# Band attention: the scores take two pairs of banks in turn, the turned exponentials one pair

**Trace summary.** One profiled execution on the slowest core, in us unless ns is written; L12 is line 12 of the kernel. 1 busy time (PEld: TensorE's weight loads), 2 busy tenths in 40 slices (PEclk: granted clock), 3 DMA queues, 4 the chain that ended last, 5 costly groups with the idle time before them and its releaser, 6 DMA issues. The chain is left out here.

```text
span 3980.1 us, 42772 instructions
## 1 busy us (share of the span) xinstructions
PE 3569.4 (90%) x17428; PEld 2892.1 (73%) x17428; DVE 1755.8 (44%) x2581; ACT 1067.7 (27%) x1818; POOL 498.4 (13%) x578
## 2 busy tenths in 40 slices
PE   7955779899999998999999799999969976679997
PEld 6843458688888876888888688788859864367776
DVE  2266544444444457444444432110127755533333
ACT  3211342211111113111111132221126654322222
POOL 0046300000000001000000012000115620001111
PEclk9966989899999999999999999999979985589998
DMA  3100022511111123111111223332234322332110
GB/s 124 38 6 13 6 90 96 177 56 48 48 48 48 48 81 125 48 48 48 48 48 38 77 99 141 107 116 90 78 112 117 96 68 80 101 123 69 52 69 22
DMA packets 217956, 293.20 MB, mean 74 GB/s; under 512 B 29056, under 2 KB 158872, under 8 KB 215680
## 3 DMA queue, kind: packets, MB, share of 16 engines
q1 hardware_dynamic: 205264, 249.36, 20.6%
q0 software_dynamic: 10192, 32.71, 2.1%
q10 hardware_dynamic: 2304, 8.39, 0.5%
HBM read 226.13 MB, written 66.25 MB: 73 GB/s over the span
## 5 line engine op out<-in xcount | busy, mean ns | idle before, releaser
L120 PE MATMUL bank<-n_hi,gate_up_lo 128*128 128x512 f32 x1408 | 548.0, 389 | 0.2 <-DVE n_lo L143 0.2
L121 PE MATMUL bank<-n_lo,gate_up_hi 128*128 128x512 f32 x1408 | 548.0, 389 | 0.0
L122 PE MATMUL bank<-n_hi,gate_up_hi 128*128 128x512 f32 x1408 | 548.0, 389 | 0.0
L1344 DVE TENSOR_TENSOR ff_acc<-ff_acc,bank 128x1024 f32<-128x1024 f32 x352 | 418.2, 1217 | 28.8 <-PE bank L122 5.2
L1332 DVE TENSOR_TENSOR ff<-silu,bank 128x512 f32<-128x512 f32 x88 | 60.5, 687 | 624.2 <-PE bank L122 610.9
L120 PEld LDWEIGHTS bank<-n_hi,gate_up_lo 128*128 128x128 f32 x1408 | 264.3, 188 | 55.2 <-issue 0.4
L121 PEld LDWEIGHTS bank<-n_lo,gate_up_hi 128*128 128x128 f32 x1408 | 264.3, 188 | 54.9
L122 PEld LDWEIGHTS bank<-n_hi,gate_up_hi 128*128 128x128 f32 x1408 | 264.4, 188 | 54.8
L120 PE MATMUL bank<-down_hi,ff_lo 128*128 128x512 f32 x704 | 277.2, 394 | 17.0 <-DVE ff_acc L1344 8.5
L121 PE MATMUL bank<-down_lo,ff_hi 128*128 128x512 f32 x704 | 276.0, 392 | 0.0
L122 PE MATMUL bank<-down_hi,ff_hi 128*128 128x512 f32 x704 | 275.8, 392 | 0.0
(11 more groups left out here) (355 smaller groups left out, 7205.9 us busy)
## 6 DMA issues: line engine op xcount, KB each, us to landing
pw_stage<-in_w_in SPq DMA_DIRECT2D x56, 512.0 KB, 4.3
ff_stage<-in_w_gate SPq DMA_DIRECT2D x44, 512.0 KB, 4.0
ff_stage<-in_w_up SPq DMA_DIRECT2D x44, 512.0 KB, 5.3
ff_stage<-in_w_down SPq DMA_DIRECT2D x44, 512.0 KB, 3.5
x_ring<-in_x SPq DMA_DIRECT2D x16, 512.0 KB, 3.4
x_res<-in_x SPq DMA_DIRECT2D x16, 512.0 KB, 3.4
h<-x_res ACTq DMA_DIRECT2D x16, 512.0 KB, 2.6
z<-h SPq DMA_DIRECT2D x16, 512.0 KB, 4.0
```

Source lines behind the costliest of these rows:

```text
L120: e.matmul(out, lhs[1], rhs[0], start=first, stop=False)
L121: e.matmul(out, lhs[0], rhs[1], start=False, stop=False)
L122: return e.matmul(out, lhs[0], rhs[0], start=False, stop=last)
L1344: e.tensor_tensor(both, both, banks[pair][:, :, :], ALU.add).then_inc(*added.up())
```

**Starting point.**

| what | us |
|---|---|
| time, median of 3 runs | 3981.41 (3966.19 to 3986.78) |
| the profiled execution, its own time | 3981.85 |
| its span | 3980.1 |
| PE busy in the span | 3569.4 (90%) |
| first and last start of a score reduction (L1862), 128 of them | 2961.4 and 3241.0 |
| PE busy in 3000 to 3100 and in 3100 to 3200, of 100 each, granted clock 1.00 | 95.41 and 94.11 |
| DVE busy in the same stretches | 74.93 and 74.70 |
| ACT busy in the same stretches | 67.41 and 67.14 |
| one instruction at five blocks: bias and row extreme (L1862, DVE) | 0.820 |
| exponentials (L1763, ACT) | 0.827 |
| high part (L1772, ACT) | 0.707 |
| low part (L143, DVE) | 0.813 |
| value product of one block, one part (L1922, PE) | 0.28, overlapped |

**Task.**

```python
def one_chunk(args):
    c, q_blk = args
    start = c * CHUNK
    k_blk = lax.dynamic_slice_in_dim(k_pad, start, BAND, axis=2)
    v_blk = lax.dynamic_slice_in_dim(v_pad, start, BAND, axis=2)
    sc = jnp.einsum('bhqd,bhkd->bhqk', q_blk, k_blk).astype(jnp.float32) * scale + bias
    valid = (start - left + kj) >= 0
    sc = jnp.where(valid, sc, -1e30)
    pr = jax.nn.softmax(sc, axis=-1)
    return jnp.einsum('bhqk,bhkd->bhqd', pr.astype(v_blk.dtype), v_blk)
```

**Patch.** The scores of unit `u` go to pair `u % 2` instead of always pair 0, so PE waits for the reduction of unit `u - 2` and not of `u - 1`. The transposes of every unit go to pair 2, so PE waits for the low part of unit `m - 1` and not of `m - 2` before the transposes of `m`. No instruction is added or removed.

```diff
 # scalar
-                    e.activation(ET_hi[:, m % 3, 0:W], joined(banks[1 + m % 2], W),
+                    e.activation(ET_hi[:, m % 3, 0:W], joined(banks[2], W),
                                  ACT.Copy).then_inc(*ET_high.up())
 # vector
-                    low_part(e, ET_lo[:, m % 3, 0:W], joined(banks[1 + m % 2], W),
+                    low_part(e, ET_lo[:, m % 3, 0:W], joined(banks[2], W),
                              ET_hi[:, m % 3, 0:W]).then_inc(*ET_low.up())
...
-                        S[:, u % 3, 0:W], joined(banks[0], W), bias[:, h, BAND_W - W:BAND_W], 1.0,
+                        S[:, u % 3, 0:W], joined(banks[u % 2], W), bias[:, h, BAND_W - W:BAND_W], 1.0,
 # tensor
-                    if u:
-                        e.wait_ge(*maxed(u))
+                    if u >= 2:
+                        e.wait_ge(*maxed(u - 1))
...
-                            done = e.matmul(banks[0][:, x // W5, 0:w],
+                            done = e.matmul(banks[u % 2][:, x // W5, 0:w],
                                             q_st[:, i, qt * P:(qt + 1) * P], kk[:, i, ks],
                                             start=part == 0, stop=part == 1)
                     done.then_inc(*scored.up())
                 if 2 <= u < n_units + 2:
                     m = u - 2
-                    nk, pb = geometry(m)[2], banks[1 + m % 2]
+                    nk, pb = geometry(m)[2], banks[2]
                     e.wait_ge(*exped(m + 1))
-                    if m >= 2:
-                        e.wait_ge(*ET_low(m - 1))
+                    if m >= 1:
+                        e.wait_ge(*ET_low(m))
```

**Predicted.** PE was taken to bound the attention, busy 95 of 100 us. Full-turn groups cost 24 us and heads' starts 22, removed waits included: 46 us in all, giving 4027 us, 1.2% slower, range 4008 to 4055.

**After the run.** The kernel now needs 2.1% more time.

The changed kernel takes 4061.95 us (median of 4 runs, 4056.45 to 4075.38) against 3981.49 us before: ratio 1.0212, 95% interval 1.019 to 1.0235. It is slower by 2.1%; 1.2% was forecast.

What follows compares the result with a forecast made beforehand.

Steps and rivals of the forecast that it cites:

- the ring: Attention: with one pair, transposes wait until the previous unit's high then low part is read out; 2.39 us against PE's 2.33.
- a turn that finishes a group: Attention: DVE's sum and scaling come ahead of the low part, so this turn takes about 3.66 us, against 2.81 before.
- ordinary five-block turn: Attention: transposes, high part, low part and a hand-off of about 0.06 us take 2.39 us, against 2.33 before.
- the short units: Each head's start, with the full units behind: cheap for PE before, now carrying ring and finish; 2.7 us per head, 22 in all.
- 24 groups of four full turns: Attention: each group takes 10.8 us (3 x 2.39 + 3.66) against 9.8 before, costing 24 us in all.
- its last argument: Attention, upward risk: more idle time on PE could lower its granted clock; no size given.
- the likeliest case: Whole kernel: slower by over 0.5%, chance 0.88, with 4027 us predicted, 1.2% slower.
- the removed wait: Attention: PE's wait for the score reduction goes, 9.6 us in 200, some 13 us over the 280 us stage.
- The way to the other side: Attention: ACT and DVE close up, the ring fits under PE's 2.33 us, time is 3968 us; no separate chance given.

**Why the direction was right and the size was wrong.**

**The main cause.** Giving the turned exponentials one pair of PSUM banks instead of two ties each unit's transposes to the low part of the unit before. The stretch of the attention from the first to the last score reduction grew from 279.6 to 361.0 us, and with the scores put back on one pair, so that only the transposes' pair was taken away, it still took 360.6. The changed kernel's 81.4 us split in three, by the same stretch in runs that took one part away (one trace each):

| term | how it is worked out | us |
|---|---|---|
| the ring without a group's finish, net of what the finish cost before | 293.5 (group finish moved out of the ring) less 279.6 (before) | 13.9 |
| the group's finish inside the ring | 325.0 (filler matmuls, clock held) less 293.5 | 31.5 |
| the granted clock, 0.85 on average in the stretch | 361.0 (as changed) less 325.0 | 36.0 |

The first term is a net one: before, a turn that finishes a group already took 2.81 us where an ordinary one took 2.33, and no run moved the finish there. So 13.9 us is not the price of the ring alone, and the first two terms are shown only as these differences.

**The ring at full clock was sized rightly in sum.** The prediction had 2.39 us for an ordinary five-block turn and 3.66 us for one that finishes a group, and summed that, with an estimate for the short units, to 46 us. Measured were 2.48 and 3.54 us, and 45.4 us in all with the clock held at 1.00. That the sum met within 1 us is in part luck: at the measured turns its 24 groups of four full turns come to 28 us (3 x 2.48 + 3.54 = 10.98 against 9.8 before) where it had 24, which leaves 17 us for the heads' starts, for which it had put an estimate of 22. The ordinary turn was a little long because the hand-off from DVE to the transposes' first matmul took 0.15 us (the low part ended at 3083.99, the matmul started at 3084.14) and not the 0.06 assumed; the group's turn was a little short because the scaling took 0.42 us in it, and 0.63 us in the turn that the forecast was read from.

**The step that failed: the clock was named and left out of the sum.** The prediction said in its last argument that more idle time on PE could lower its granted clock, gave it no price, and kept it out of the likeliest case. The trace of the changed kernel shows the clock at 0.85 on average in the attention where it had been 0.98: at the start of each head but the first it fell to 1.2 GHz for 10 to 17 us. PE's turn of work was 2.33 us at full clock against a ring of 2.48, so PE had 6% of slack in an ordinary turn, far less than half clock takes: at half clock PE did 39 matmuls in 10 us instead of 70, and the turns of a head's first three units took 3.2 to 3.7 us, where they take 1.7 to 2.9 with the clock held. Filling PE's waits with 19 useless matmuls a head of 512 columns held the clock at 1.00, cut the attention's stretch from 361.0 to 325.0 us and took the time from 4061.95 to 4032.48 us. With this term, 46 + 36 = 82 us, the forecast would have met the 80.5 us that were measured.

The Trainium skill, "TensorE: Matmul & The Clock Gate", section "A second HAM failure mode: psum-queue depth-cycling", tells of a kernel in which small idle times between groups of matmuls, with PSUM buffers cycled, let the clock go to and fro and lose throughput between bursts. This trace agrees: the clock stands at 1.00 or 0.50, to and fro at seven of eight heads' starts, after waits of 0.45 and 1.45 us.

**That the removed wait would be worth little was right, and more so.** Before, PE waited 9.6 us in 200 for the score reduction, some 13 us over the stage. With the ring in force that wait vanishes inside PE's new one even with one score pair: the stretch was 360.6 us with one, 361.0 with two. The second score pair bought no more than the few us that two traces with six and seven falls of the clock can hide.

**The way to the other side did not open.** It supposed that ACT and DVE close up until the ring fits under PE's turn. They did close up, each started as the one before it ended, and 2.48 us, 3.54 in a group's turn, was still more than 2.33.

**What to carry to other kernels.**

Before a buffer is taken from one step and given to another, add up the ring that the single buffer closes (write, read by the one engine, read by the next, hand-off) and hold it against the bounding engine's turn, and ask what else stands in those engines' queues inside the ring: here a group's sum and scaling, done ahead of the low part, cost 31.5 us, and 0.84 us of DVE work moved a turn or two later took them out, and the falls of the clock with them. When a change puts waits on TensorE, price the clock as a term of its own: look for the place where the waits bunch (short units, a loop's start) and count what follows at half clock. A few matmuls that nobody reads, put into a wait, are a cheap way to separate a wait from the clock that it costs.

**What the runs showed of the hardware.**

- The granted clock fell after two waits of only 0.45 and 1.45 us, 3.55 us apart, on an engine that had been busy 8.69 of the 10 us before. It came back 10 to 17 us later, and stayed at 0.50 from 3056 to 3066 though PE was busy for all of these 10 us. Where PE waited 1.06 us in the middle of a head, with five-block units around it, it stayed at 1.00.
- The same two waits don't always bring the fall: with the scores on one pair, the last head had them (0.45 and 1.46 us, PE busy 7.57 of 10 us) at a clock of 1.00. What decided stays open.
- At half clock PE was busy 9.27 of 10 us, with one wait of 0.73 us for the ring. A mean clock of 0.85 is 1.2 GHz for about 30% of 361 us. Half of that, about 54 us, would have been lost if PE had bounded all of it; 36.0 us were, and the difference (an estimate) is time that PE would have waited for the ring anyway.
- Added work made the kernel faster: 19 matmuls more a head, and 36.0 us less in the stage.
